# TensorE's loop over the experts written out with direct branches and a hint from a register

**Profile.** How to read it: one execution, slowest core, us unless ns; L and a number is a source line. 1 busy time by engine, 2 the same in 40 slices (tenths; PEclk the granted TensorE clock), 3 DMA queues, 4 the chain that set the end, 5 groups by cost and what they waited for, 6 DMA issues and landing times.

```text
span 1632.5 us, 22292 instructions
## 1 busy us (share of the span) xinstructions
PE 1473.9 (90%) x7971; PEld 1232.6 (76%) x7972; DVE 974.1 (60%) x827; ACT 843.5 (52%) x821; POOL 29.1 (2%) x35
## 2 busy tenths in 40 slices
PE   8987999999888996999898799969999996998895
PEld 6866888878567675888676799969999775776674
DVE  4633645446976996887898010001000997898897
ACT  5446544335654786676787000010002787787784
POOL 0000000000600000000000000000000000000000
PEclk9969999999988998999999899989999998999998
DMA  9510555536015899899899588647877999899994
GB/s 340 199 56 25 181 181 180 178 131 234 27 33 188 317 399 368 288 360 332 299 385 401 178 277 284 250 157 259 286 270 239 344 395 397 305 395 396 327 393 194
DMA packets 184439, 426.35 MB, mean 261 GB/s; under 512 B 8196, under 2 KB 11444, under 8 KB 184278
## 3 DMA queue, kind: packets, MB, share of 16 engines
q1 hardware_dynamic: 184278, 423.86, 71.8%
HBM read 422.77 MB, written 1.06 MB: 260 GB/s over the span
## 4 chain that ended last, share of the span: by engine, by line
PE 67%; issue 10%; ACT 8%; DVE 7%; DMA 5%; DVEq 1%; ACTq 0%; SPq 0%
PE ps L1758 18%; PE ps L1705 8%; PE ps L1711 8%; PE ps L1316 7%; PE ps L1318 7%; PE ps L1317 7%; ACT whi L489 6%; DVE wlo L829 4%; DMA raw<-in_od_exp_down_dram 3%; DMA raw<-in_od_exp_gate_dram 2%; PE ps L1708 2%; PE ps L1796 1%; PE ps L1358 1%; DVE cv L1062 1%; PE ps L1765 1%
## 5 line engine op out<-in xcount | busy, mean ns | idle before, releaser
L829 DVE TENSOR_TENSOR wlo<-raw,whi 128x2048 fp32r<-128x2048 f32 x315 | 717.2, 2292 | 227.4 <-ACT whi L489 222.4
L489 ACT CAST whi<-raw 128x2048 fp32r<-128x2048 f32 x315 | 601.2, 1911 | 302.9 <-PE ps L1318 169.6
L1705 PE MATMUL ps<-whi,g_hi 128*128 128x512 f32 x672 | 212.2, 439 | 55.3 <-issue 39.4
L1758 PE MATMUL ps<-g_w,raw 128*128 128x136 f32 x1680 | 209.6, 284 | 25.4 <-issue 25.4
L1758 PEld LDWEIGHTS ps<-g_w,raw 128*128 128x128 f32 x1680 | 204.1, 194 | 26.6 <-issue 26.4
L1705 PEld LDWEIGHTS ps<-whi,g_hi 128*128 128x128 f32 x672 | 126.0, 196 | 106.9 <-issue 60.4
L1711 PE MATMUL ps<-wlo,g_hi 128*128 128x512 f32 x672 | 187.0, 400 | 2.7 <-DVE wlo L829 2.7
L1711 PEld LDWEIGHTS ps<-wlo,g_hi 128*128 128x128 f32 x672 | 128.7, 192 | 35.1 <-DVE wlo L829 3.5
L1229 DVE TENSOR_TENSOR ea_w<-ps,e_a 128x1024 f32<-128x1024 f32 x14 | 17.1, 1225 | 175.4 <-PE ps L1765 175.4
L780 ACT ACTIVATE e_a<-ps 128x1024 f32<-128x1024 f32 x14 | 14.3, 1024 | 199.1 <-PE ps L1765 199.1
L1758 PE MATMUL ps<-ea_w,raw 128*128 128x136 f32 x840 | 101.9, 279 | 0.0
(11 more groups left out here) (301 smaller groups left out, 1924.5 us busy)
## 6 DMA issues: line engine op xcount, KB each, us to landing
raw<-in_od_exp_gate_dram SPq DMA_DIRECT2D x112, 1024.0 KB, 6.8
raw<-in_od_exp_up_dram SPq DMA_DIRECT2D x112, 1024.0 KB, 6.9
raw<-in_od_exp_down_dram SPq DMA_DIRECT2D x112, 1024.0 KB, 9.0
raw<-in_ev_w_in_dram SPq DMA_DIRECT2D x12, 1024.0 KB, 11.4
raw<-in_ev_ffn_gate_dram SPq DMA_DIRECT2D x11, 1024.0 KB, 5.1
raw<-in_ev_ffn_up_dram SPq DMA_DIRECT2D x11, 1024.0 KB, 5.0
raw<-in_ev_ffn_down_dram SPq DMA_DIRECT2D x11, 1024.0 KB, 4.9
raw<-in_od_w_in_dram SPq DMA_DIRECT2D x10, 1024.0 KB, 5.3
```

The source lines that it names most:

```text
L489: act.copy(whi[:, r, :], raw[:, s, :]).then_inc(hi_done, 1)
L829: dve.tensor_tensor(wlo[:, r, :], raw[:, s, :], whi[:, r, :].bitcast(F32), ALU.subtract).then_inc(lo_done, 1)
L1705: pe.matmul(dst, a_hi, b_hi, start=first, stop=False)
L1758: ins = pe.matmul(dst, w_, a_, start=start, stop=True, skip_group_check=True)
```

**Starting point.**

| what | value |
|---|---|
| time, median of 3 runs | 1633.57 us (1630.57 to 1636.75) |
| profiled execution, its own time | 1634.27 us |
| its span | 1632.5 us |
| PE busy | 1473.9 us (90%) |
| DVE busy | 974.1 us (60%) |
| ACT busy | 843.5 us (52%) |
| mean granted TensorE clock | 0.95 |
| chain that ended last | PE 67%, issue 10%, ACT 8%, DVE 7%, DMA 5% |

**Computes.**

```python
def moe_swiglu(h, w_router, w_gate, w_up, w_down):
    ...
    top_vals, top_idx = lax.top_k(logits, TOP_K)
    gates = jax.nn.softmax(top_vals, axis=-1)
    combine = jnp.sum(jax.nn.one_hot(top_idx, N_EXPERTS, dtype=jnp.float32) * gates[..., None], axis=1)
    ...
    for e in range(N_EXPERTS):
        out = out + combine[:, e:e + 1] * swiglu(t, w_gate[e], w_up[e], w_down[e])
```

**Change tried.** TensorE's loop no longer comes from `each_expert`. There are now two blocks of code, `narrow_top` and `wide_top`, each a whole pass for any j of 0 to 6. The index of the pass and the classes of this expert and the one before are kept in registers. At u = LOOK = GATHER_AT - 2 = 29 each pass reads the class of the next expert and a new word, `narrow_i`, which VectorE writes beside `cls_i` (1 where the next expert is narrow, 0 where it's wide, and 0 for expert 7). The closing branch of either block goes straight to `narrow_top` if the next expert is narrow; a hint for this branch is executed at unit 29, and a register tells in it whether the branch will be taken (0) or not (1). If it isn't taken, a short block behind it (`narrow_left`, `wide_left`) branches to `wide_top`, or, after pass 6, to `passes_done`; these branches have no hint. Pass 7 is a copy of its own, as before. VectorE has one more memset and one more small operation in the routing.

```diff
--- before.py
+++ after.py
@@ -268,6 +268,7 @@
             slot = sb("slot", [P, T, N_EXP], F32, moe)
             twin_a = sb("twin_a", [P, T, N_EXP], F32, moe)
             cls_i = sb("cls_i", [P, 1 + N_EXP], I32, moe)
+            narrow_i = sb("narrow_i", [P, N_EXP], I32, moe)
 
             y_hi = [ea_hi[:, 8 * t:8 * t + 8, :].rearrange("p k s -> p (k s)") for t in range(2)]
             y_lo = [ea_lo[:, 12 + 8 * t:20 + 8 * t, :].rearrange("p k s -> p (k s)") for t in range(2)]
@@ -1154,6 +1155,7 @@
                 last = dve.scalar_tensor_tensor(out=slot[:, t, :], in0=ps[:, 2 + t, 0:N_EXP], scalar=4.0 * SEQ + 1.0,
                                                 in1=sel[:, t, :], op0=ALU.add, op1=ALU.mult)
             dve.memset(cls_i[:, 0:1], 0)
+            dve.memset(narrow_i[:, LAST:N_EXP], 0)
             for i, most in enumerate((H, P, WIDE)):
                 last = dve.tensor_scalar(over_f[:, i, :], ps[:, 4, 0:N_EXP], float(most), None, ALU.is_gt)
             link(last)
@@ -1161,6 +1163,7 @@
             dve.tensor_tensor(over_f[:, 3, :], over_f[:, 0, :], over_f[:, 1, :], ALU.add)
             link(dve.tensor_scalar(over_f[:, 4, :], over_f[:, 0, :], -4.0 * SEQ - H, float(H), ALU.mult, ALU.add))
             dve.tensor_tensor(cls_i[:, 1:1 + N_EXP], over_f[:, 3, :], over_f[:, 2, :], ALU.add)
+            dve.tensor_scalar(narrow_i[:, 0:LAST], over_f[:, 1, 0:LAST], -1.0, 1.0, ALU.mult, ALU.add)
             link(dve.scalar_tensor_tensor(out=over_f[:, 4, :], in0=over_f[:, 1, :], scalar=4.0 * SEQ,
                                           in1=over_f[:, 4, :], op0=ALU.mult, op1=ALU.add))
             for t in range(T):
@@ -1859,22 +1862,68 @@
                         pe.wait_ge(S["pk"], j + 2)
                     gather(j + 1, u - GATHER_AT)
 
-            def expert(j, last):
-                cls, was = class_of(pe, j), class_of(pe, j - 1)
+
+
+            only = [pe.engine]
+            at, cls_r, was_r, other = (nc.alloc_registers(f"expert_{n}", engines=only)
+                                       for n in ("at", "class", "class_before", "not_narrow"))
+
+            def look_ahead(j):
+                nxt = class_of(pe, j + 1)
+                narrow = pe.value_load(narrow_i[0:1, bass.ds(j + 1, 1)], min_val=0, max_val=1)
+                nc.regs_alu(other, 1, narrow, op=ALU.subtract)
+                return nxt
+
+            def narrow_unit(j, u, cls, was, last):
+                with pe.If(cls < 1):
+                    split_step(j, u, True)
+                with pe.Else():
+                    split_step(j, u, False)
+                around(j, u, was, last)
+
+            def wide_one(j, u, cls, was, last):
+                wide_step(j, u, cls)
+                around(j, u, was, last)
+
+            def looped(one, otherwise):
+
+                j = nc.snap(at, min_val=0, max_val=LAST - 1)
+                cls, was = nc.snap(cls_r, min_val=0, max_val=3), nc.snap(was_r, min_val=0, max_val=3)
                 pe.wait_ge(S["ga_ev"], GATHERS * j + GATHERS)
-                with pe.If(cls < 2):
-                    for u in range(JOB):
-                        with pe.If(cls < 1):
-                            split_step(j, u, True)
-                        with pe.Else():
-                            split_step(j, u, False)
-                        around(j, u, was, last)
-                with pe.Else():
-                    for u in range(JOB):
-                        wide_step(j, u, cls)
-                        around(j, u, was, last)
-
-            each_expert(pe, expert)
+                for u in range(JOB):
+                    if u == LOOK:
+                        nxt = look_ahead(j)
+                        closing = pe.mark_branch_hint_location(hint=other[pe.engine])
+                    one(j, u, cls, was, False)
+                nc.regs_mov(was_r, cls)
+                nc.regs_mov(cls_r, nxt)
+                nc.regs_alu(at, at, 1, op=ALU.add)
+                pe.br_lt(other, 1, on_true="narrow_top", on_false=otherwise).branch_hint(closing)
+
+            LOOK = GATHER_AT - 2
+            first = class_of(pe, 0)
+            nc.regs_mov(at, 0)
+            nc.regs_mov(was_r, 0)
+            nc.regs_mov(cls_r, first)
+            pe.br_lt(first, 2, on_true="narrow_top", on_false="wide_top")
+            with nc.body("narrow_top", valid_engines=only):
+                looped(narrow_unit, "narrow_left")
+            with nc.body("narrow_left", valid_engines=only):
+                pe.br_lt(at, LAST, on_true="wide_top", on_false="passes_done")
+            with nc.body("wide_top", valid_engines=only):
+                looped(wide_one, "wide_left")
+            with nc.body("wide_left", valid_engines=only):
+                pe.br_lt(at, LAST, on_true="wide_top", on_false="passes_done")
+            nc.switch_bb("passes_done")
+
+            cls, was = class_of(pe, LAST), class_of(pe, LAST - 1)
+            pe.wait_ge(S["ga_ev"], GATHERS * LAST + GATHERS)
+            with pe.If(cls < 2):
+                for u in range(JOB):
+                    narrow_unit(LAST, u, cls, was, True)
+            with pe.Else():
+                for u in range(JOB):
+                    wide_one(LAST, u, cls, was, True)
             scatter(N_EXP, class_of(pe, N_EXP - 1))
 
 
```

**After the run.** Change in run time: -2.4%.

The changed kernel takes 1591.83 us (median of 4, 1587.55 to 1599.14) against 1632.07 us (median of 4, 1628.94 to 1636.75) before: a ratio of 0.9756, 95% interval 0.9712 to 0.98. The prediction was 1592 us. The profiled execution took 1592.49 us with a span of 1590.6 us, 41.9 us less than the span before.

A forecast was written before the change was run, and what follows sets the result against it. TensorE lacked instructions at the loop's close; folded passes were also held by DVE, ACT's casts and DMA. Terms 13.4 + 4.1 + 12.4 + 4.2 + 9.3 - 2.0 - 0.2 = 41.2 us gave 1592 us, range 1580 to 1607.

The forecast's parts named there:

- Narrow to narrow: Closing edge between narrow passes: one announced branch replaces the far jumps and reads; 13.4 us gained after pass 0.
- The 1.5 us for the clock: First unit behind the gap after a narrow pass: 3.6 us against 2.1 for the second, so 1.5 us more gained.
- the first wlo after pass 0: Start of pass 1: the first unit's wlo would be late next, leaving 1.4 us of the 13.3 us gap.
- After pass 1: Edge into pass 2: gap of 4.7 us, ACT's fourth cast the next limit, 4.1 us gained (bounds 0 and 6.2).
- The gaps of under 2 us, ended by wlo: Expected sign after passes 0, 1 and 5: gaps under 2 us remain, ended by DVE's wlo.
- After pass 5: Pass 6 with its edge falls from 121.7 us to DMA's 112.0 plus some 0.4: 9.3 us gained (bounds 0.9 and 11).
- Narrow to wide: Edge from pass 2 to pass 3: of 12.6 us 0.2 stay for two short branches, 12.4 us gained (bounds 9 and 15).
- I let the two cancel: First units of pass 3: 2.8 us gained from the clock set against 2.8 us more shown by skipped code.
- The sign that I had set for being wrong: Start of wide passes: first units starving for code by more than the clock gives would show the prediction wrong.
- Wide to wide: Edge after pass 3: far fetch and skip at 3.4 us each leave 6.8 of 11.0, 4.2 us gained (bounds 0 and 7.6).
- look_ahead: Two reads ahead of unit 29: hidden in folded passes, 1 us each in wide ones, -2.0 us (bounds 0 and -5.8).

The follow-up runs named there:

- e1: Changed kernel without its one hint, blocks and branches as they are: 1602.83 us, ratio to before 0.9825.
- e5: Changed kernel with VectorE's four additions of the expert before moved ahead of the fifth wlo in narrow passes: 1591.07 us.
- e10: Changed kernel with the additions ahead of the fifth wlo and only the first half of each down-weight unit loaded: 1578.90 us.
- e3: Changed kernel without the code that wide passes skip (form for pass 0, part for class 3): 1574.21 us, ratio to before 0.9674.
- e9: Changed kernel plus hints for every far branch, a lean wide block ahead of the old one, and additions ahead of the fifth wlo: 1569.19 us, ratio to before 0.9585.
- e6: Changed kernel with the two reads and the hint at the last unit (41) instead of unit 29: 1611.17 us.
- e11: Changed kernel with the two reads and the hint at unit 1 instead of unit 29: 1598.17 us.
- e2: Changed kernel with the hint fixed at taken in place of the register: 1597.44 us, ratio to before 0.9808.

**Why the prediction was right, and where not.**

**What bounds the kernel.** Right: the issue gaps were far branches. The branch records of TensorE's sequencer in the kernel before show it directly. In the gap of 13.3 us after pass 0 the one over the wide code (L1867) took 6.19 us, and the back edge behind it (L468) 5.79 us, though its hint stood:

```profile
L1867 PEldq COMPARE_BRANCH  x3: 68/183/6192, 630.7 to 633.3; - x3
L468 PEldq COMPARE_BRANCH  x1: 5793/5793/5793, 639.6 to 639.6; - x1
```

After pass 5 they took 6.24 and 5.82 us. After passes 1 and 2, also behind a far branch (3.53 and 6.22 us), the back edge took 3.22 and 4.70 us; after the wide passes 3 and 4, where no far branch comes just before it, 1.72 and 0.57 us. e1 shows both parts of the gain, 28 us by the shorter road and 11 by the hint. At the same edges, after passes 0 and 5, the branches without a hint leave gaps of 5.6 and 5.7 us in e1, the announced ones none in the changed kernel. The prediction put the gaps "exactly where the loop closes"; 64.6 of the 68.2 us are there, and one of the others mattered, as the step from narrow to wide shows below.

**Narrow to narrow.** Right: the branch that I had put at nothing took 0.45, 0.35 and 0.46 us after passes 0, 1 and 5, with no gap; what goes on between its hint and the branch no run shows. The 1.5 us for the clock are the first unit behind the gap against the second; the clock granted in the gaps was 0.61 to 0.71. I left 1.4 us for the first wlo after pass 0; there was none, and pass 1 gained 14.4 instead of 13.4. After pass 1 3.4 instead of 4.1: the wait for the additions rose from 1.75 to 4.09 us, which I hadn't priced. The gaps of under 2 us, ended by wlo, that I had named for passes 0, 1 and 5 aren't there.

**After pass 5.** 8.8 against 9.3, and DMA is the holder, as e5 and e10 show. But the sum named one holder, where the handover stands 2 us below it; the changed profile alone, with 3 waits of ScalarE for DMA where many were expected, wouldn't have told.

**Narrow to wide: the step that failed.** The edge itself came out as I had it: the closing branch, its register at "not taken", took 0.07 us and the short one behind it 0.07, and pass 3 began 0 us behind pass 2. But "I let the two cancel": the term of 12.4 us came out as 5.8. I had taken the skip to show once, 2.8 us, against 2.8 us that the clock would give back. It shows three times, 2.06 + 4.38 + 2.47 = 8.9 us, in the first unit too, and the longest stop brings the clock down for another 1.7 us. From the end of pass 2 to the start of pass 3's fifth unit it was 34.0 us before, 21.6 us by my term, and 28.1 us measured; e3, without the skipped code, takes 16.5. e3 measures the price of the skip in the whole pass as 11.7 us. The sign that I had set for being wrong, that the first wide units stand by issue for more than the clock gives, thus came. A part of it stood in the trace of before, in the fourth unit of pass 3, at full clock, between the lines of the earlier trace rows:

```profile
925.20 1.78 PE L1758 MATMUL ps<-g_w,raw 128*128 128x136 f32 x14 [1.63 <-issue]
```

The rest had been hidden, or paid, in the gap.

**Wide to wide.** 6.1 instead of 3.2. A gap of 5.66 us is left, where I had 6.8, and the first unit's 30 matmuls run 5.3 us against 6.55; a stop of 1.15 us behind it is new. The far branch has no hint, as predicted; e9 takes the gap to nothing.

**look_ahead.** Charged with 2.0 us, it cost next to nothing in the wide passes: in pass 3 unit 29 starts some 0.1 us later than others do. In folded passes it shows as 0.3 to 0.4 us of issue. e6 and e11 show where the same reads do cost: one unit ahead of the end (1.1 us), and in the second unit of a pass (0.3 to 1.4 us).

**Not foreseen.** 2.6 us at the start of the loop: before, TensorE stood 1.77 us by issue ahead of pass 0, and after a wait for the additions it ran a unit at a granted clock of 0.50 (2.69 us for four matmuls at 535.42); changed, the same four take 1.50 us at 534.54. And 2.2 us in pass 7, of which 1.3 are the same thing, 2.69 us before and 1.42 after for the four matmuls behind the wait for the additions. The prediction has no term for either. Together they and pass 4 repaid pass 3. The total of 1592 us thus owes its closeness to luck: by the table the terms missed by 8.0 us one way and 8.9 the other. Had the signs fallen by chance, the root of their squares, some 7 us, would have been the error to expect.

**What to carry to other kernels.**

Here each issue gap at the loop's edge was a far branch, and the branch's own record named it (before, after pass 0: 6.19 and 5.79 us of a gap of 13.3). So lay the likely next block straight behind it or announce it, in time (7 us ahead was enough in e6, 1 us wasn't), and give each successor that it can have its own hint. Skipped code was paid too (27 instruction packets against 13, and 11.7 us, in pass 3), so keep rare forms out of the block, behind it. And price each gap against what holds the pass behind it: before pass 1, which is TensorE's, all of it came back; before pass 6, which DMA holds, a part (the last 5.7 us of gap were worth 2.7).

**What the runs showed of the hardware.**

The branches are those of TensorE's sequencer, each by its own record in the trace.

**Far branches without a hint.** They took 6.2 to 6.3 us where the DMA share was 1.05: 6.19, 6.22, 6.24 and 6.21 us after passes 0, 2, 5 and 6 (before), 6.32 and 6.33 after passes 0 and 5 (e1), 6.26 into pass 7 (changed kernel). After pass 1, at a share of 0.96, it was 3.53 us (before) and 3.36 (e1), after pass 3, at 0.65, 3.87 (changed kernel), after pass 4, at 0.60, 3.71 (e1), and behind pass 7, at 0.01 to 0.02, 3.84 (before) and 3.27 (changed kernel). The share alone doesn't set it: the branch over the narrow code after pass 3 took 5.47 us at 0.25 (before). As gaps of TensorE those at 1.05 were 5.6 us (e1) to 6.6 us (changed kernel, into pass 7). Between the wide passes, with the skip behind it, the gap was 5.4 to 5.9 us, of which 2.4 are left without skipped code (e3). After pass 1 the branch of 3.53 us ran under a busy TensorE (3.50 of 3.50 us from 774.5, before).

**Hints.** With its hint 13 units ahead the closing branch took 0.35 to 0.58 us after passes 0, 1, 4 and 5, where the register was 0, and left no gap (changed kernel). Where the register was 1, after pass 2, pass 3 began 0 us behind; with the hint fixed at taken there was a gap of 5.53 us (e2). After pass 3, also at 1, the two agree, 5.66 and 5.57 us. A hint that stood for 40 units brought no issue gap inside the narrow passes but those of its two reads, 0.3 to 1.4 us (e11). One that ran 1 us ahead of its branch left 5.8 us of stop (e6, after pass 0), one that ran 7 us ahead 0.47 (e6, after pass 4). The hinted back edge took 5.79, 3.22, 4.70 and 5.82 us where a far branch without a hint stood just ahead of it, and 1.72 and 0.57 us where none did (before).

**The clock.** Of the stops at the start of pass 3 those of 2.06 and 2.47 us left it at 1.00, and in that of 4.38 us it was at 0.50 from 880 us, 1 us into the stop (changed kernel). Behind the wait of 3.50 us for an addition it was 0.50 from 1357.0 to 1359.5, and the next four matmuls took 2.69 us instead of 1.09, which adds 1.6 us to the wait.
